# Weight-block sums of a gate and up pair: accumulating transfers inside SBUF in place of VectorE additions

**Trace summary.** How to read it: one execution, slowest core, us unless ns; L and a number is a source line. 1 busy time by engine, 2 the same in 40 slices (tenths; PEclk the granted TensorE clock), 3 DMA queues, 4 the chain that set the end, 5 groups by cost and what they waited for, 6 DMA issues and landing times.

```text
span 1641.6 us, 23808 instructions
## 1 busy us (share of the span) xinstructions
PE 1607.0 (98%) x9444; PEld 1557.7 (95%) x9444; DVE 1046.7 (64%) x1620; ACT 662.7 (40%) x1068; POOL 81.1 (5%) x50
## 2 busy tenths in 40 slices
PE   7999999999999999999999999999999999999998
PEld 6999889989999999999999888798999999999998
DVE  5433665676786577477654666677767747756764
ACT  4432224453343144144442566555424414423431
POOL 3000100000000000000122112000000000000000
PEclk9999999999999999999999999999999999999999
DMA  4122002121222222222223211022222321221222
GB/s 138 52 58 58 26 14 77 52 77 49 81 77 68 61 78 74 69 65 71 71 69 89 61 46 42 12 87 55 65 73 70 84 71 52 71 84 52 77 77 79
DMA packets 197294, 108.12 MB, mean 66 GB/s; under 512 B 5536, under 2 KB 195104, under 8 KB 197184
## 3 DMA queue, kind: packets, MB, share of 16 engines
q1 hardware_dynamic: 195520, 104.61, 22.6%
q0 software_dynamic: 288, 1.57, 0.3%
q10 hardware_dynamic: 1376, 0.42, 0.1%
HBM read 99.51 MB, written 3.15 MB: 63 GB/s over the span
## 4 chain that ended last, share of the span: by engine, by line
PE 93%; DVE 4%; ACT 1%; issue 1%; DMA 0%; SPq 0%; DVEq 0%; ACTq 0%
PE unit_ps L567 15%; PE unit_ps L569 14%; PE unit_ps L568 14%; PE unit_ps L867 13%; PE unit_ps L869 13%; PE unit_ps L868 12%; PE unit_ps L1034 2%; PE misc_ps L732 1%; PE misc_ps L1001 1%; PE misc_ps L567 1%; PE misc_ps L569 1%; PE misc_ps L568 1%; PE unit_ps L760 1%; PE misc_ps L718 1%; PE unit_ps L765 1%
## 5 line engine op out<-in xcount | busy, mean ns | idle before, releaser
L867 PE MATMUL unit_ps<-h_pair,w_hi 128*128 128x384 f32 x1232 | 412.9, 335 | 6.1 <-ACT t L1342 3.7
L869 PE MATMUL unit_ps<-h_pair,w_lo 128*128 128x384 f32 x1232 | 411.7, 334 | 0.0
L868 PE MATMUL unit_ps<-h_pair,w_hi 128*128 128x384 f32 x1232 | 411.6, 334 | 0.0
L567 PE MATMUL unit_ps<-pair_b,w_hi 128*128 128x384 f32 x960 | 322.8, 336 | 6.5 <-DVE w_lo L1483 5.1
L569 PE MATMUL unit_ps<-pair_b,w_lo 128*128 128x384 f32 x960 | 320.9, 334 | 0.0
L568 PE MATMUL unit_ps<-pair_b,w_hi 128*128 128x384 f32 x960 | 320.9, 334 | 0.0
L867 PEld LDWEIGHTS unit_ps<-h_pair,w_hi 128*128 128x128 f32 x1232 | 231.3, 188 | 8.8 <-ACT t L1342 5.0
L868 PEld LDWEIGHTS unit_ps<-h_pair,w_hi 128*128 128x128 f32 x1232 | 231.3, 188 | 0.0
L869 PEld LDWEIGHTS unit_ps<-h_pair,w_lo 128*128 128x128 f32 x1232 | 231.3, 188 | 0.0
L567 PEld LDWEIGHTS unit_ps<-pair_b,w_hi 128*128 128x128 f32 x960 | 180.3, 188 | 8.8 <-DVE w_lo L1483 6.3
L1119 ACT ACTIVATE w_hi<-w_raw 128x1024 fp32r<-128x1024 f32 (+3 forms) x83 | 78.7, 948 | 257.5 <-PE unit_ps L569 195.6
(11 more groups left out here) (251 smaller groups left out, 2070.1 us busy)
## 6 DMA issues: line engine op xcount, KB each, us to landing
w_raw<-in_w_gate SPq DMA_DIRECT2D x22, 512.0 KB, 4.0
w_raw<-in_w_up SPq DMA_DIRECT2D x22, 512.0 KB, 5.2
w_raw_more<-in_w_gate SPq DMA_DIRECT2D x22, 512.0 KB, 4.0
w_raw_more<-in_w_up SPq DMA_DIRECT2D x22, 512.0 KB, 5.3
w_raw<-in_w_down SPq DMA_DIRECT2D x24, 384.0 KB, 3.6
w_raw_more<-in_w_down SPq DMA_DIRECT2D x24, 384.0 KB, 3.5
w_raw<-in_ab_w_in SPq DMA_DIRECT2D x16, 512.0 KB, 4.0
w_raw<-in_c_w_in SPq DMA_DIRECT2D x12, 512.0 KB, 3.8
```

Source lines behind the costliest of these rows:

```text
L567: pe.matmul(out, w_hi, m_hi, start=start, stop=False)
L867: pe.matmul(out, hi, m_hi, start=starts and k == 0, stop=False, skip_group_check=True)
L868: pe.matmul(out, hi, m_lo, start=False, stop=False, skip_group_check=True)
L869: last = pe.matmul(out, lo, m_hi, start=False, stop=k == HK - 1, skip_group_check=True)
```

**Starting point.**

| what | value |
|---|---|
| time, median of 3 runs | 1643.69 us (1640.1 to 1645.12) |
| span of the profiled execution (no time of its own is recorded beside the three runs) | 1641.6 us |
| TensorE matmul busy | 1607.0 us (98%) |
| TensorE weight load busy | 1557.7 us (95%) |
| VectorE busy | 1046.7 us (64%) |
| ScalarE busy | 662.7 us (40%) |
| GpSimd busy | 81.1 us (5%) |
| transfers issued by SyncE (queue q1), share of 16 engines | 22.6% |
| transfers issued by GpSimd (queue q0) | 1.57 MB, 0.3% |
| chain that ended last | PE 93%, DVE 4%, ACT 1%, issue 1% |

**Task.**

```python
def rms_norm(x, gain):
    xf = x.astype(jnp.float32)
    y = xf * lax.rsqrt(jnp.mean(xf * xf, axis=-1, keepdims=True) + NORM_EPS)
    return (y * gain.astype(jnp.float32)).astype(x.dtype)

def swiglu_ffn(x, norm_g, w_gate, w_up, w_down):
    h = rms_norm(x, norm_g)
    return x + (jax.nn.silu(h @ w_gate) * (h @ w_up)) @ w_down

def trunk(...):
    for i in range(DEPTH):                      # DEPTH = 2
        ...                                     # layer 0: gated linear attention + Fourier mixing, layer 1: attention
        x = swiglu_ffn(x, ffn_norm[i], ffn_w_gate[i], ffn_w_up[i], ffn_w_down[i])
    return x
```

**Modification.** VectorE's four additions per pair go. SyncE loads the upper half of the up tile a second time, from HBM into one of two sum tiles (`first_sum`). GpSimd then issues five accumulating transfers of 128 x 512 (256 KB) per pair, SBUF to SBUF, each adding its source onto its destination: lower up onto the sum tile, upper gate onto it, upper up onto the upper gate in its raw slot, lower up onto the upper up in its raw slot, lower gate onto the sum tile. Each waits for the landing of the one that it builds on, or for the low part of the operand that it overwrites. The two sum tiles alternate between pairs. GpSimd issues them in one fixed order, in which the first transfer of the next pair stands ahead of the fourth and fifth of the present one, except in the last pair of a chunk.

```diff
         def product_source(n):
 
             (gate, _), (up, _) = RAW_AT[n]
-            return (raws[gate][:, 0:HK, :], raws[gate][:, HK:, :], wsum[1][:, :, :], raws[gate][:, 0:HK, :],
-                    wsum[0][:, :, :], raws[up][:, HK:, :], wsum[1][:, :, :])[PAIR_OF[n][1]]
+            q, j = PAIR_OF[n]
+            return (raws[gate][:, 0:HK, :], raws[gate][:, HK:, :], wsum[q % 2][:, :, :], raws[gate][:, 0:HK, :],
+                    raws[up][:, 0:HK, :], raws[up][:, HK:, :], wsum[q % 2][:, :, :])[j]
...
+            def first_sum(q, src):
...
+                if q >= 2:
+                    sp.wait_ge(lo_split, PAIR_AT[q - 2] + PRODUCTS - KT)
+                sp.dma_start(wsum[q % 2][:, :, :], src.rearrange("(k p) n -> p k n", p=P)).then_inc(sum_landed[q % 2], 16)
...
                         for mat in (w_gate, w_up):
                             weights(mat[layer][:, (first + i) * P:(first + i + 1) * P], KT)
+                        first_sum(FT * layer + first + i,
+                                  w_up[layer][0:HK * P, (first + i) * P:(first + i + 1) * P])
...
-                    act.wait_ge(sums_ready, 4 * q + {2: 2, 3: 3, 4: 1, 6: 4}[j])
+                    act.wait_ge({2: gate_added, 3: tops_added, 4: ups_added, 6: all_added}[j], 16 * (q + 1))
                 act.activation(whi[:, HALF_AT[n], :, :], source, ACT.Copy).then_inc(hi_split, 1)
...
-            def weight_sums(n):
...
-                if j == 1:
-                    dve.wait_ge(weights_landed[up], 16 * turn)
-                    dve.tensor_tensor(wsum[0][:, :, :], raws[up][:, 0:HK, :], raws[up][:, HK:, :], ALU.add).then_inc(sums_ready, 1)
-                    dve.wait_ge(sums_ready, 4 * q + 1)
-                    dve.tensor_tensor(wsum[1][:, :, :], wsum[0][:, :, :], raws[gate][:, 0:HK, :], ALU.add).then_inc(sums_ready, 1)
-                elif j == 2:
...
-                    dve.tensor_tensor(raws[gate][:, 0:HK, :], raws[gate][:, 0:HK, :], raws[up][:, 0:HK, :], ALU.add).then_inc(
-                        sums_ready, 1)
-                elif j == 5:
...
-                    dve.tensor_tensor(wsum[1][:, :, :], wsum[1][:, :, :], raws[gate][:, HK:, :], ALU.add).then_inc(sums_ready, 1)
...
+                def with_lower_up(q):
+                    up, turn = slots(q)[1]
+                    pool.wait_ge(weights_landed[up], 16 * turn)
+                    pool.wait_ge(sum_landed[q % 2], 16 * (q // 2 + 1))
+                    pool.dma_start(wsum[q % 2][:, :, :], raws[up][:, HK:, :], accum_op=ALU.add).then_inc(up_added, 16)
+
+                def with_upper_gate(q):
+                    gate, turn = slots(q)[0]
+                    pool.wait_ge(weights_landed[gate], 16 * turn)
+                    pool.wait_ge(up_added, 16 * (q + 1))
+                    pool.dma_start(wsum[q % 2][:, :, :], raws[gate][:, 0:HK, :], accum_op=ALU.add).then_inc(gate_added, 16)
+
+                def upper_parts(q):
+                    (gate, _), (up, _) = slots(q)
+                    pool.wait_ge(gate_added, 16 * (q + 1))
+                    pool.wait_ge(lo_split, PAIR_AT[q] - KT + 1)
+                    pool.dma_start(raws[gate][:, 0:HK, :], raws[up][:, 0:HK, :], accum_op=ALU.add).then_inc(tops_added, 16)
+
+                def up_parts(q):
+                    up, _ = slots(q)[1]
+                    pool.wait_ge(tops_added, 16 * (q + 1))
+                    pool.dma_start(raws[up][:, 0:HK, :], raws[up][:, HK:, :], accum_op=ALU.add).then_inc(ups_added, 16)
+
+                def all_parts(q):
+                    gate, _ = slots(q)[0]
+                    pool.wait_ge(lo_split, PAIR_AT[q] + 2 - KT + 1)
+                    pool.dma_start(wsum[q % 2][:, :, :], raws[gate][:, HK:, :], accum_op=ALU.add).then_inc(all_added, 16)
+
+                first, end = FT * layer, FT * (layer + 1)
+                with_lower_up(first)
+                with_upper_gate(first)
+                lasts = [first + sum(CHUNKS[:c + 1]) - 1 for c in range(len(CHUNKS))]
+                for q in range(first, end):
+                    upper_parts(q)
+                    if q not in lasts:
+                        with_lower_up(q + 1)
+                    up_parts(q)
+                    all_parts(q)
+                    if q in lasts and q + 1 < end:
+                        with_lower_up(q + 1)
+                    if q + 1 < end:
+                        with_upper_gate(q + 1)
```

More of the change, by code:

```diff
@@ L83 @@
 FNET_END = BASE["ab_out"]
+PAIR_AT = [BASE[f"gate_up{_l}{_c}"] + PRODUCTS * _i for _l in range(2) for _c, _t in enumerate(CHUNKS) for _i in range(_t)]
 DEPTH = {BASE[f"down{_l}{_c}"] + _j: _t for _l in range(2) for _c, _t in enumerate(CHUNKS) for _j in range(KT)}
@@ L399, in trunk_kernel @@
         h_squared = sem("h_squared")
-        sums_ready = sem("sums_ready")
+        sum_landed = [sem(f"sum_landed{j}") for j in range(2)]
+        up_added, gate_added, tops_added, ups_added, all_added = (sem("up_added"), sem("gate_added"), sem("tops_added"),
+                                                                  sem("ups_added"), sem("all_added"))
         h_full, n_ready, hp_hi, hp_lo = sem("h_full"), sem("n_ready"), sem("hp_hi"), sem("hp_lo")
@@ L501, in weights @@
                     weights_landed[slot], 16)
+            def first_sum(q, src):
+                if q == 0:
+                    sp.wait_ge(mixed_lo, HEADS + 2 * FG)
+                    sp.wait_ge(state_sum, 2 * NS)
+                elif q == FT:
+                    sp.wait_ge(qk_lo, len(QK))
+                    sp.wait_ge(pT_done, len(STEPS))
+                if q >= 2:
+                    sp.wait_ge(lo_split, PAIR_AT[q - 2] + PRODUCTS - KT)
+                sp.dma_start(wsum[q % 2][:, :, :], src.rearrange("(k p) n -> p k n", p=P)).then_inc(sum_landed[q % 2], 16)
             def turn_head(i):
@@ L1487, in split_lo @@
                                   ALU.subtract).then_inc(lo_split, 1)
-            def weight_sums(n):
-                q, j = PAIR_OF[n]
-                (gate, _), (up, turn) = RAW_AT[n]
-                if j == 1:
-                    dve.wait_ge(weights_landed[up], 16 * turn)
-                    dve.tensor_tensor(wsum[0][:, :, :], raws[up][:, 0:HK, :], raws[up][:, HK:, :], ALU.add).then_inc(sums_ready, 1)
-                    dve.wait_ge(sums_ready, 4 * q + 1)
-                    dve.tensor_tensor(wsum[1][:, :, :], wsum[0][:, :, :], raws[gate][:, 0:HK, :], ALU.add).then_inc(sums_ready, 1)
-                elif j == 2:
-                    dve.wait_ge(sums_ready, 4 * q + 2)
-                    dve.tensor_tensor(raws[gate][:, 0:HK, :], raws[gate][:, 0:HK, :], raws[up][:, 0:HK, :], ALU.add).then_inc(
-                        sums_ready, 1)
-                elif j == 5:
-                    dve.wait_ge(sums_ready, 4 * q + 3)
-                    dve.wait_ge(lo_split, n - KT)
-                    dve.tensor_tensor(wsum[1][:, :, :], wsum[1][:, :, :], raws[gate][:, HK:, :], ALU.add).then_inc(sums_ready, 1)
             def ahead(n):
@@ L1509, in ahead @@
                     split_lo(m)
-                    if m in PAIR_OF:
-                        weight_sums(m)
             def gain_lo(f, gain, pair, tile):
@@ L1810, in project @@
                 lo(3, f, nsum[:, 0, :])
-                weight_sums(PREP[n][0])
                 lo(4, f, nsum[:, 1, :])
                 split_lo(PREP[n][1])
-                weight_sums(PREP[n][1])
                 fourth(f)
@@ L1893, in ffn @@
                         ahead(n + 3)
+                        if q:
+                            dve.wait_ge(act_lo, q)
                         dve.wait_ge(p7_kept, q + 1)
@@ L2046, in _, with weight_sums, slots @@
             keys(3)
+            def weight_sums(layer):
+                def slots(q):
+                    return RAW_AT[PAIR_AT[q]]
+                def with_lower_up(q):
[35 more added lines that the diff above has]
+                        with_upper_gate(q + 1)
+            weight_sums(0)
             squares(2, CHAIN["ffn0"])
@@ L2067, in _ @@
                 pool.tensor_tensor(pair[:, 1, :], T[4][:, :], pair[:, 0, :].bitcast(F32), ALU.subtract).then_inc(qk_lo, 1)
+            weight_sums(1)
 def _tables():
```

**Forecast.** The prediction took TensorE to bound the feed-forward block. About 26 of 44 pairs losing 1.2 us each, 31 us, less 2 us won, gave 1643.7 + 31 - 2 = 1673 us, range 1641 to 1750.

**Outcome.** The kernel now needs 4.6% more time.

The change is slower. It takes 1721.6 us (median of 4 runs, 1717.4 to 1724.67) beside 1641.89 us for the kernel before (4 runs): ratio 1.0461, 95% interval 1.044 to 1.0482. The profiled executions are 1723.0 and 1641.6 us long, 81.4 us apart.

A forecast was written before the change was run, and what follows sets the result against it.

The forecast's parts named there:

- What VectorE's additions were worth: Feed-forward block: taking four additions from VectorE wins at most 6 us, 0.4%, probably 2 or 3.
- Where the new wait would sit: GpSimd's queue within a chunk: fourth sum behind next pair's first accumulation and extra load; lateness passes on, 0 to 52 us.
- How much a pair would lose: Runs of pairs within chunks: about 26 of 44 pairs lose 0 to 2 us each, likeliest 1.2 us, 31 us.
- the way from the loads to the operand: Third pair: up tile issued 363.55, extra load landed near 370, fourth sum issued 371, high and low part done 375.5 to 377.5.
- The estimate of 3 to 5 us for an accumulation: GpSimd's fourth sum: a 256 KB accumulating transfer, queued behind another, lands in 3 to 5 us, at 374 to 376.
- strongest way to the other side: Transfers land within 2.5 us, hidden behind products; shorter queues return most of 6 us: 1639 us; faster was given 0.09.
- The rival that the order alone did it: GpSimd's queue: fourth sum behind the extra load costs the time; reordering gives 1655 to 1685 us; no chance stated.

**Why the kernel became slower, and where the prediction went wrong.**

**The main cause.** Within a chunk GpSimd issued the next pair's first accumulation, which waits for an extra load from HBM, ahead of the fourth of the present pair's five transfers, which makes the operand of the fifth of its seven products (the fourth sum); and these transfers shared the transfer engines with the loads. That closed a ring: loads of the next pair, first accumulation, fourth sum, last low part of the pair, free slots, the next loads. A turn took 17.5 us in the median where a pair had taken 14.5 us, so TensorE stood still: its wait in front of a product's first weight load, in total, rose from 8.8 to 79.7 us. With that fourth sum alone back on VectorE, and all else as in the change, the kernel took 1667.2 us in place of 1721.6.

**What VectorE's additions were worth: right.** The prediction said that the four additions lie off the path and that at most the 6.1 us of TensorE's waits could be won. With the four additions left out and nothing in their place the kernel took 1639.33 us beside 1645.31, 6.0 us less. VectorE's 64% busy time was no bound.

**Where the new wait would sit: right.** The prediction named the fourth sum, behind the next pair's extra load, and lateness passed on through the slots. The change showed it: TensorE waited 40.1 us for the second of the copies that ScalarE makes for each pair, and that copy stands behind the split of the fourth sum.

**How much a pair would lose: wrong, and this is the step that failed.** The prediction counted 26 of the 44 pairs as passing their lateness on, took 1.2 us for each, 31 us, and 2 us off for the additions. The stretches of products grew by 78 us, 3.0 us for each of the 26, and the median turn was 3.0 us longer. The direction was right; the size per pair was not. The sum went wrong in three places.

1. It made the way from the loads to the operand too short. It put the extra load's landing 6.5 us behind the issue of the up tile's load and the fourth sum's issue 7.5 us behind; in two turns in a row they came 7.2 and 8.4, and 8.3 and 9.4 us behind. High and low part were to be done 12.4 to 14.4 us after the gate load's issue; they were done 15.0 and 15.6 us after it. The share of the transfer engines in a stretch of six pairs rose from 0.25 to 0.67. Without the extra load and with all accumulations the kernel took 1671.78 us, with half of each accumulation 1672.67, with plain copies, which occupy the engines half as long, 1660.88. Any of the three took back most of the loss, so these gains don't add up; we read this as a ring 3 us too long per pair, which any 2 or 3 us mend. The Trainium skill's page "DMA: Bandwidth & Descriptors", section "Issuing engines are not separate DMA queues", says that transfers interleave on the same 16 engines whoever issues them; the traces agree, with an accumulation from GpSimd that landed in 6.0 us in the median when it went out beside SyncE's loads and in 3.4 us when they had landed.
2. It left out the third transfer, upper up onto upper gate. It can't go before the low part of the pair's first product is made, which is when the next loads leave, and the first of ScalarE's copies for a pair stands behind its operand: 21.8 us of waits. In one turn it went out 1.1 us after the gate load and its operand was split 7.1 us later. With that sum back on VectorE alone, the kernel took 1708.43 us.
3. It left out what went with the waits on TensorE's clock. By the mean granted clock, 0.996 of 1641.6 us before and 0.990 of 1723.0 us after, about 10.7 us more were lost to the clock, over the whole span. With the 70.9 us that the waits in front of weight loads grew by, that makes 81.6 of the 81.4 us measured; that it fits so closely is partly luck, since the clock was also low for part of a wait. Counted from the starts of the matmuls in the stretches of products alone, longer waits make about 65 of the 78 us, and matmuls that start 0.3 us apart in place of 0.17 about 12.

The estimate of 3 to 5 us for an accumulation was fair: the fourth landed in 4.3 us in the median, and its operand was split 4.9 and 4.4 us after its issue in those two turns. The prediction's strongest way to the other side, landings within 2.5 us that hide behind the products, would not have made the kernel faster either: with the five transfers as plain copies, which landed in 2.3 to 2.8 us in the median but for the third (4.9), it took 1660.88 us beside 1645.31.

**The rival that the order alone did it: false.** With the fourth and fifth transfer issued ahead of the next pair's first the kernel took 1729.88 us. The wait moved from ScalarE's second copy (40.1 to 4.8 us) to its first (21.8 to 56.6 us), as first, second and third transfer now followed each other in a ring of 18.4 us. In this order it fell only with the third sum on VectorE as well, to 1668.75 us.

**What stays open.** With the extra load moved ahead of the gate and up tiles the kernel took 1738.58 us; that the up tile and the third transfer land later is shown, and the mean granted clock fell from 0.990 to 0.980, but why the third transfer lands later, and how the 17 us divide, isn't. With transfers in the first pair of each layer alone it took 1643.57 us beside 1646.72, ratio 0.9984 (0.9972 to 0.9997), but the stretches in which that edit acts were longer, so its gain isn't explained either.

**What to carry to other kernels.**

Work on an engine that isn't the bound is worth no more than the waits that it ends on the bounding engine; look there before moving it, and here that was 6 us. Replacing a short instruction by a transfer turned 0.7 us into 3.3 to 6.0 here, and what decides is whether it lies on a ring from buffer release to buffer release: add up that ring with the landings as they are under the new traffic, and compare it with the period of the loop; one transfer per pair that landed in 3.3 us, with 6.3 us from its issue to its use, cost nothing (1644.8 beside 1645.07 us). When a ring is only a little too long, many single remedies each seem to be the cause, so run several before naming one.

**What the runs showed of the hardware.**

An accumulating transfer of 256 KB inside SBUF landed in 4.0 us where a plain copy of the same size took 2.5 (medians of the first, second and fifth of a pair's transfers); their queue occupied the engines 20.0% of the span where that of the copies took 9.8%, with 59.26 MB in either case. Half the size landed in 3.0 us. What else was in flight counted as much: alone, one per pair, an accumulation landed in 3.3 us, issued beside three loads from HBM in 6.0, and for copies the two places gave 2.3 and 4.9 us. The Trainium skill's page "DMA: Bandwidth & Descriptors", section "Anatomy of one DMA — SWDGE (gpsimd) path", gives 2.0 us and the bytes at 436 GB/s, 2.6 us for 256 KB as an estimate by that page; the copy's 2.5 us agrees, the accumulation is not covered by it. GpSimd's issue has a longer record for an accumulation, 0.86 us beside 0.54 for a copy, and up to 1.56 for one issued right behind others. But the next issue begins as soon: 0.54 us apart in the kernel after (478.17, 478.71 and 479.24 in its timeline: 0.86, 1.21 and 1.56 us long), 0.52 us in the kernel with copies:

```profile
461.18 0.54 POOL L2055 DMA_DIRECT2D w_sum<-w_raw_more  x1 [6.44 <-DMA w_sum<-in_w_up]
461.70 0.54 POOL L2072 DMA_DIRECT2D w_raw<-w_raw  x1
```

A wait cost more than its own length. In the first pair of the kernel after TensorE waited 6.62 us, until 349.84. The clock granted was 1.00 of 2.4 GHz in a stretch that ends early in the wait, 0.64 in one that begins in it and ends behind it, and 0.90 in the next, so that part of the work behind the wait ran at 1.2 GHz: its first matmuls start 0.32 us apart, where those ahead of the wait start 0.17 us apart. The rows give each stretch, its length, busy time and instructions of TensorE, its weight loads, VectorE, ScalarE and GpSimd, granted clock, share of the transfer engines and GB/s:

```profile
338.00:344.50 6.50, 5.07 (x28) 4.43 (x26) 4.14 (x7) 3.32 (x7) 1.16 (x3) 1.00 0.71 186
345.70:352.50 6.80, 2.66 (x8) 2.66 (x9) 3.05 (x5) 2.98 (x6) 1.11 (x2) 0.64 0.77 130
353.00:360.00 7.00, 7.00 (x47) 7.00 (x46) 2.34 (x4) 1.41 (x3) 0.86 (x2) 0.90 0.87 220
```
